# PEER layer on one core: the first chunk's experts gathered in two halves of heads

**Trace summary.** One profiled execution on the slowest core, in us unless ns is written; L12 is line 12 of the kernel. 1 busy time (PEld: TensorE's weight loads), 2 busy tenths in 40 slices (PEclk: granted clock), 3 DMA queues, 4 the chain that ended last, 5 costly groups with the idle time before them and its releaser, 6 DMA issues.

```text
span 3555.7 us, 28657 instructions
## 1 busy us (share of the span) xinstructions
PE 2583.1 (73%) x8934; PEld 1155.9 (33%) x8934; DVE 2119.9 (60%) x4655; ACT 768.3 (22%) x1823; POOL 2172.9 (61%) x2227
## 2 busy tenths in 40 slices
PE   7997845686777757886579677876777777744498
PEld 4774424223422332323232332233232423111122
DVE  4458589766666665556565766666556666555400
ACT  2227512022212221222112211222122212100111
POOL 6990026556666666666566665666666666666665
PEclk9999967797889878897789787987888788967799
DMA  8323239789999999999899998999999999999998
GB/s 275 109 81 122 77 135 358 299 305 349 366 369 347 378 359 357 344 375 336 341 363 363 367 369 343 341 373 367 355 351 369 340 371 354 373 366 378 358 369 327
DMA packets 327583, 1144.92 MB, mean 322 GB/s; under 512 B 46213, under 2 KB 49797, under 8 KB 325256
## 3 DMA queue, kind: packets, MB, share of 16 engines
q0 software_dynamic: 299520, 1090.65, 81.6%
q1 hardware_dynamic: 27914, 52.44, 4.2%
HBM read 1134.57 MB, written 8.39 MB: 321 GB/s over the span
## 4 chain that ended last, share of the span: by engine, by line
PE 36%; POOL 16%; issue 15%; DVE 13%; another core or an unknown queue 11%; DMA 5%; ACT 4%; DVEq 0%; SPq 0%; POOLq 0%; ACTq 0%
PE psum L1770 16%; POOL arena L530 16%; PE psum L1703 4%; DMA arena<-in_v,arena 3%; DVE arena L1331 3%; PE psum L1519 3%; PE psum L1638 2%; PE psum L1606 2%; PE psum L1497 1%; PE psum L1626 1%; DMA arena<-in_u,idx_u 1%; PE psum L1500 1%; PE psum L1645 1%; DVE arena L1212 1%
## 5 line engine op out<-in xcount | busy, mean ns | idle before, releaser
L1331 DVE CUSTOM_DVE_ANT_0 arena<-arena,psum 128x1024 f32<-128x1024 f32 x1024 | 1222.2, 1219 | 467.0 <-DMA arena<-in_u,idx_u 402.2
L1770 PE MATMUL psum<-arena 128*32 128x512 f32 x4096 | 1250.6, 656 | 244.5 <-DMA arena<-in_v,arena 196.2
L530 POOL DMA_INDIRECT arena<-in_u,idx_u x1024 | 968.3, 946 | 626.3 <-issue 299.0
L530 POOL DMA_INDIRECT arena<-in_v,arena x1024 | 977.8, 955 | 550.6 <-issue 257.4
L1770 PEld LDWEIGHTS psum<-arena 128*32 128x32 f32 x4096 | 334.3, 116 | 1092.1 <-issue 1012.0
L821 ACT ACTIVATE arena<-arena 128x32 f32<-128x32 f32 x1024 | 282.8, 315 | 1379.1 <-PE psum L1770 661.3
L1626 PE MATMUL psum<-ident,arena 128*128 128x128 f32 x560 | 119.9, 343 | 300.2 <-issue 205.0
L1703 PE MATMUL psum<-wbig,arena 128*128 128x512 f32 x512 | 246.2, 633 | 16.4 <-issue 15.3
L1638 PE MATMUL psum<-arena,v 128*64 128x128 f32 x1120 | 219.3, 381 | 26.4 <-ACT arena L744 19.0
L1638 PEld LDWEIGHTS psum<-arena,v 128*64 128x64 f32 x1120 | 203.4, 204 | 46.7 <-ACT arena L744 33.5
L1606 PE MATMUL psum<-kT,arena 64*128 64x512 f32 (+1 forms) x384 | 176.3, 598 | 46.4 <-ACT arena L733 25.9
(11 more groups left out here) (241 smaller groups left out, 2124.4 us busy)
## 6 DMA issues: line engine op xcount, KB each, us to landing
arena<-in_w_mod POOLq DMA_DIRECT2D x32, 512.0 KB, 4.2
arena<-in_u,idx_u POOLq DMA_INDIRECT x1024
arena<-in_v,arena POOLq DMA_INDIRECT x1024
wbig<-in_wq SPq DMA_DIRECT2D x1, 7168.0 KB, 21.4
arena<-in_xin SPq DMA_DIRECT2D x5, 1024.0 KB, 7.4
arena<-in_w_mod SPq DMA_DIRECT2D x2, 2048.0 KB, 10.6
wbig<-in_w_mod SPq DMA_DIRECT2D x2, 2048.0 KB, 20.5
arena<-in_xin SPq DMA_DIRECT2D x8, 512.0 KB
```

What stands on the lines that cost most here:

```text
L530: pool.indirect_dma_start(ring[:, r, :], None, t[table], bass.IndirectOffsetOnAxis(idx[:, j:j + 1], 0)).then_inc(got[r], 16)
L1331: V.tensor_tensor_reduce(ring[:, r, :], ring[:, r, :], hx_cur, 1.0, 0.0, ALU.mult, ALU.add, act_[:, j:j + 1]).then_inc(S["u_used"], 1)
L1770: ins = M(bank(4 + b)[QP * q:QP * q + QP, :], lhsT=sel[:, j % SELS, :], rhs=ring[:, r, 512 * b:512 * b + 512], start=(i == 0), stop=(i == ...
```

**Timings so far.**

| what | value |
|---|---|
| median of 3 runs | 3551.57 us |
| the profiled execution | 3557.48 us, span 3555.7 us |
| PE busy | 2583.1 us (73%) |
| DVE busy | 2119.9 us (60%) |
| ACT busy | 768.3 us (22%) |
| POOL busy | 2172.9 us (61%) |
| gathers (software queue) | 1090.65 MB, 81.6% of 16 engines' span |
| granted TensorE clock, mean | 0.844 |

**Reference program.**

```python
def one(xc):                                   # 128 tokens
    q = (xc @ wq).reshape(PEER_CHUNK, PEER_HEADS, 2, PEER_DKEY // 2)
    s = jnp.einsum('nhpd,hpkd->nhpk', q, subkeys).astype(jnp.float32)
    s1, i1 = lax.top_k(s[:, :, 0], PEER_TOPK)
    s2, i2 = lax.top_k(s[:, :, 1], PEER_TOPK)
    cand_s = (s1[..., :, None] + s2[..., None, :]).reshape(PEER_CHUNK, PEER_HEADS, PEER_TOPK * PEER_TOPK)
    cand_i = (i1[..., :, None] * PEER_NKEYS + i2[..., None, :]).reshape(PEER_CHUNK, PEER_HEADS, PEER_TOPK * PEER_TOPK)
    top_s, pos = lax.top_k(cand_s, PEER_TOPK)
    idx = jnp.take_along_axis(cand_i, pos, axis=-1)
    g = jax.nn.softmax(top_s, axis=-1).astype(xc.dtype)
    act = jax.nn.gelu(jnp.einsum('nhkd,nd->nhk', u[idx], xc))
    return jnp.einsum('nhk,nhkd->nd', g * act, v[idx])
...
x_mid = x + g1 * rmsnorm(mix_x, g_post_mix[l])
hx2 = modulate(rmsnorm(x_mid, g_pre_ffn[l]), sh2, sc2)
ffn_x = peer(hx2, peer_wq[l], peer_subkeys[l], peer_u[l], peer_v[l])
x = x_mid + g2 * rmsnorm(ffn_x, g_post_ffn[l])
```

**Change tried.** Slots are ordered by head, so slots 0 to 63 are the first four heads. The first chunk is now done as U of 64 slots, V of the first four heads for all 128 tokens, U of the other 64 slots, V of the other four heads. A V gather of the first chunk brings 64 experts of each of two tokens instead of 128 experts of one, so that there are still 128 of them; indices and weights are transposed in halves for this, and the selecting matrix has two ones. Attention of the second chunk, which ran beside U of the first, now runs beside V of the first half, with one bank for its transposes instead of two. The post stage of the second chunk runs beside the second half of U. Of the second half's V gathers 42 (FIRST_LEAD) come ahead of the second chunk's U, then one after each 6 U (FIRST_RUN), and the last one behind. Places in the ring are now looked up in one list. The core of the diff:

```diff
+FIRST_LEAD, FIRST_RUN = 42, 6
...
+        order = [("u", 0, j) for j in range(HALF_SLOTS)] + [("v", 0, j) for j in range(HALF_SLOTS)]
+        order += [("u", 0, j) for j in range(HALF_SLOTS, SLOTS)]
+        order += [("v", 0, j) for j in range(HALF_SLOTS, HALF_SLOTS + FIRST_LEAD)]
+        for j in range(SLOTS):
+            order.append(("u", 1, j))
+            if j % FIRST_RUN == FIRST_RUN - 1:
+                order.append(("v", 0, HALF_SLOTS + FIRST_LEAD + j // FIRST_RUN))
+        order += [("v", 0, j) for j in range(HALF_SLOTS + FIRST_LEAD + SLOTS // FIRST_RUN, SLOTS)]
+        for c in range(1, NX - 1):
+            order += [("v", c, j) for j in range(LEAD)]
+            for b in range(0, SLOTS - TAIL - LEAD, RUN):
+                order += [("u", c + 1, j) for j in range(2 * b, 2 * b + 2 * RUN)]
+                order += [("v", c, j) for j in range(LEAD + b, LEAD + b + RUN)]
+            order += [("v", c, j) for j in range(SLOTS - TAIL, SLOTS)]
+        order += [("v", NX - 1, j) for j in range(SLOTS)]
+        place = {which: i for i, which in enumerate(order)}
+
+        def landed(eng, kind, c, j):
+
+            i = place[kind, c, j]
+            eng.wait_ge(got[i % RING], 16 * (i // RING + 1))
+            return i % RING
...
             def v_gather(c, j):
...
+                if c == 0:
+                    gather("v", idx_v[1 - j // HALF_SLOTS], token(j % HALF_SLOTS), i % RING)
                 else:
-                    j = 2 * RUN * (n // (3 * RUN)) + n % (3 * RUN)
-                    pool.wait_ge(S["u_used"], c * SLOTS + (SLOTS + j + 1))
-
-            def mixed_gathers(c):
-
-                for b in range(0, SLOTS - TAIL - LEAD, RUN):
-                    for j in range(2 * b, 2 * b + 2 * RUN):
-                        u_gather(c + 1, j)
-                    for j in range(LEAD + b, LEAD + b + RUN):
-                        v_gather(c, j)
-                for j in range(SLOTS - TAIL, SLOTS):
-                    v_gather(c, j)
-
-            def lead_gathers(c):
-
-                for j in range(LEAD):
-                    v_gather(c, j)
-
-            for j in range(SLOTS):
-                u_gather(0, j)
-            lead_gathers(0)
-            for c in range(NX - 1):
-                mixed_gathers(c)
-                lead_gathers(c + 1)
-            for j in range(LEAD, SLOTS):
-                v_gather(NX - 1, j)
+                    gather("v", idx_v[c % 2], token(j), i % RING)
+
+            for i, (kind, c, j) in enumerate(order):
+                if kind == "u":
+                    u_gather(i, c, j)
+                else:
+                    v_gather(i, c, j)
...
+            def move_first(u):
+
+                src = bank(6 if u else 4)[:, 0:P]
+                act.wait_ge(S["wT_ready"], u + 1)
+                if u:
+                    act.wait_ge(S["v_used"], HALF_SLOTS)
+                ch.step(A(wT[0:64, :], src[0:64, :], ACT.Copy))
+                ch.link(A(wT[64:P, :].rearrange(by_token, q=QUADS)[:, :, 0:16],
+                          src[64:P, :].rearrange(by_token, q=QUADS)[:, :, 16:QP], ACT.Copy))
+                act.sem_inc(S["wT_moved"], 1)
+
             def columns(c, lo, hi):
 
                 for j in range(lo, hi):
-                    i, n = j // QUADS, QP * (j % QUADS) + j // QUADS
+                    i = j % (SLOTS if c else HALF_SLOTS) // QUADS
+                    n = QP * (j % QUADS) + i
...
-            attention(1, True, none)
+            act.wait_ge(S["hot_made"], 3)
+            gelu_first(0)
+            move_first(0)
+            made = [0]
+
+            def cols(b):
+
+                hi = min(2 * b // RUN * RUN + COLS_AHEAD, HALF_SLOTS)
+                columns(0, made[0], hi)
+                made[0] = max(made[0], hi)
+
+            cols(0)
+            attention(1, False, cols)
+            cols(SLOTS)
             post(1, none)
-            act.wait_ge(S["hot_made"], 1)
-            gelu(0)
-            move_weights(0)
-            columns(0, 0, LEAD)
+            gelu_first(1)
+            move_first(1)
+            columns(0, HALF_SLOTS, HALF_SLOTS + FIRST_LEAD)
             gates(1)
             for k in range(NX - 2):
-                made = [LEAD]
+                made = [LEAD if k else HALF_SLOTS + FIRST_LEAD]
 
                 def cols(b):
 
-                    hi = min(LEAD + b // RUN * RUN + COLS_AHEAD, SLOTS)
+                    if k:
+                        hi = min(LEAD + b // RUN * RUN + COLS_AHEAD, SLOTS)
+                    else:
+                        hi = min(HALF_SLOTS + FIRST_LEAD + b // 3 + COLS_AHEAD, SLOTS)
...
+            def turn_first():
+
+                dve.wait_ge(S["idxT_ready"], 1)
+                for u in range(2):
+                    src = bank(2)[:, u * P:u * P + P]
+                    ch.step(V.tensor_copy(idx_v[1 - u][0:64, :], src[0:64, :]))
+                    ch.step(V.tensor_copy(idx_v[1 - u][64:P, :].rearrange("p (q i) -> p q i", q=QUADS)[:, :, 0:16],
+                                          src[64:P, :].rearrange("p (q i) -> p q i", q=QUADS)[:, :, 16:QP]))
+                ch.sync()
+                dve.sem_inc(S["idxT_copied"], 1)
...
-            turn_indices(0)
+            turn_first()
             gates(0)
             fill = filler(0)
-            attention(1, fill, IN_FIRST)
+            fill(HALF_SLOTS)
+            weights_first(0)
+            attention(1, none, IN_FIRST)
             post(1, fill)
             fill(SLOTS)
-            weights(0)
-            copy(hx_cur, hx_new)
+            weights_first(1)
             copy(xm_next, xm_new)
             dve.sem_inc(S["xm_moved"], 1)
             route(1, lambda: None)
+            dve.wait_ge(S["wT_moved"], 2)
+            copy(hx_cur, hx_new)
             turn_indices(1)
             for k in range(NX - 2):
                 fill = filler(k + 1)
...
+            def turn_weights_first(u):
+
+                pe.wait_ge(S["w_ready"], u + 1)
+                for i in range(2):
+                    ins = M(bank(6 if u else 4)[64 * i:64 * i + 64, 0:P],
+                            lhsT=wt[:, HALF_SLOTS * u:HALF_SLOTS * u + HALF_SLOTS], rhs=ident[:, :],
+                            start=True, stop=True)
+                ins.then_inc(S["wT_ready"], 1)
+
+            def turn_indices_first():
+
+                pe.wait_ge(S["idx_ready"], 2)
+                for u in range(2):
+                    for i in range(2):
+                        ins = M(bank(2)[64 * i:64 * i + 64, u * P:u * P + P],
+                                lhsT=idxf[:, HALF_SLOTS * u:HALF_SLOTS * u + HALF_SLOTS], rhs=ident[:, :],
+                                start=True, stop=True)
+                ins.then_inc(S["idxT_ready"], 1)
...
-            attention(1, True, none)
+            turn_indices_first()
+            turn_weights_first(0)
+            pe.wait_ge(S["wT_moved"], 1)
+            done = [0]
+
+            def fill(b):
+
+                hi = min(2 * b // RUN * RUN, HALF_SLOTS)
+                v_slots(0, done[0], hi)
+                done[0] = max(done[0], hi)
+
+            attention(1, False, fill)
+            fill(SLOTS)
             post(1, none)
-            turn_weights(0)
-            v_slots(0, 0, TURN)
+            turn_weights_first(1)
+            v_slots(0, HALF_SLOTS, HALF_SLOTS + FIRST_LEAD)
             turn_indices(1)
-            v_slots(0, TURN, LEAD)
             for k in range(NX - 2):
-                done = [LEAD]
+                done = [LEAD if k else HALF_SLOTS + FIRST_LEAD]
 
                 def fill(b):
 
-                    hi = min(LEAD + b // RUN * RUN, SLOTS)
+                    if k:
+                        hi = min(LEAD + b // RUN * RUN, SLOTS)
+                    else:
+                        hi = min(HALF_SLOTS + FIRST_LEAD + b // 3, SLOTS)
                     v_slots(k, done[0], hi)
                     done[0] = max(done[0], hi)
```

More of the change, by code:

```diff
@@ L134, in layer @@
         lruk = sb("lruk", [P, 2 * LF])
-        ARENA = 30200
+        ARENA = 30264
         arena = sb("arena", [P, ARENA])
@@ L228, in layer @@
         hot = view(2 * QP)
+        hot2 = view(2 * QP)
         wT = view(P)
@@ L316, in layer @@
             "v_opened", "u_used", "v_used",
-            "gelu_in", "gelu_tanh", "w_ready", "wT_ready", "sel_ready", "ffn_ready", "ffn_sq", "ffn_var",
+            "gelu_in", "gelu_tanh", "w_ready", "wT_ready", "wT_moved", "sel_ready", "ffn_ready", "ffn_sq", "ffn_var",
             "ffn_sd", "ffn_out",  "out_ready", "out_stored")}
@@ L527, in _ @@
             nc.gpsimd.memset(hot[:, QP - 1:QP], 1.0).then_inc(S["hot_made"], 1)
+            ch.link(nc.gpsimd.memset(hot2, 0.0))
+            for u in range(2):
+                nc.gpsimd.memset(hot2[64 * u:64 * u + 64, QP - 1 + 16 * u:QP + 16 * u], 1.0).then_inc(S["hot_made"], 1)
             def gather(table, idx, j, r):
@@ L531, in gather, with freed, u_gather @@
```

(52 more changed lines are left out.)

**Predicted.** Gathers were taken to bound the kernel from about 740 us on. A gain of 0 to 5 us and a new 21 us hole, less 5, summed to about +11: 3562 us, range 3528 to 3598.

**Outcome.** The kernel now needs 0.78% more time.

The changed kernel took 3586.09 us, the median of 5 runs (3572.62 to 3597.33), against 3550.53 us for the kernel before, run beside it (3537.34 to 3566.55). The ratio on record is 1.0078, 95% interval 1.0041 to 1.0115: slower, by about 28 us (15 to 41). The forecast was 3562 us.

What follows compares the result with a forecast made beforehand.

Steps and rivals of the forecast that it cites:

- the gathers bound the kernel and only early holes can be won: From about 740 us the gathers bound the kernel; only holes ahead of that can be won, 32 us at most.
- the holes would move and not go: Behind the second half of U: V of the second half opens near 821 us, 92 later; 0 to 5 us won.
- attention between V slots takes 13 us a head: Second chunk's attention on PE: about 13 us a head, 8 of its own plus 8 V slots at 0.5 to 1.
- The hole behind routing: Second chunk's routing takes 83 us; 42 gathers and buffers cover 62: a new hole of 21 us, less 5.
- The strongest way to the other side: Post stage ends 25 to 30 us sooner, U with few V keeps the queue full: about 3530 us; no separate chance.

**Why the prediction was right in direction and short in size.**

The forecast was 3562 us with a chance of 0.39 for slower by over 0.5%, as a sum of +11 us. The kernel took 3586.09 us, by the ratio 0.78% or about 28 us more than before, inside the range of 3528 to 3598.

**The main cause.** The change took the second chunk's attention from beside the first U slots, where it was nearly free (the DMA share was 0.95 to 0.97 at 540-600), and put it in TensorE's queue between V slots, behind half of U. Its first row maximum came 95 us later (614 in place of 519 us), and it took 125 us in place of 89; the post stage and V of the second half then came behind it. With the halves and the two-token gathers kept and attention put back under U (with its two banks, and the post stage beside V), the kernel took 1.0031 of before in place of 1.0078: 17 of the 28 us. The same move in a variant with 60 V slots ahead of the second chunk's U gave 1.0063 in place of 1.0111. The rest is the other half of the same idea: all V slots of the first four heads are used up early and are missing as cover for the DMA later. With 16 of the 64 held back behind the second half of U, the kernel with attention under U took 0.9984 of before in place of 1.0031. That edit also lets U end and routing begin earlier, and the two were not separated. The gathers of two tokens are not the cause, as that last kernel has them too.

**That the gathers bound the kernel and only early holes can be won: right.** In all six variants the gathers issued by 1300 us (509 to 560) go with the measured time. The forecast took 1.47 us for a gather at 348 GB/s; 0.53 MB at that rate are 1.53 us, and between V's opening and the second chunk's last U slot the kernel before needed 1.49, so the slip is small. The Trainium skill's page "Perfetto Trace Analysis" (Engine Utilization, Roofline) puts the limit of a single core's 16 DMA engines at about 435 GB/s. The trace agrees: the fullest stretches of 20 us show 420 GB/s, the usual ones 350 to 375.

**That the holes would move and not go: right in kind, but it cost time.** The forecast was that the post stage (projection, norms, router queries and scores) would still end late and let V of the second half open near 821 us, with 0 to 5 us won. It opened at 847.5, or at 834.5 when the later first U slot of that execution (519.7 in place of 506.7) is taken off. So it opened 105 us later than before, with 94 us of gathers done in between: 11 us lost in place of up to 5 won. VectorE waited 12.3 us there for a tanh behind the post stage on ScalarE.

**That attention between V slots takes 13 us a head: the step that failed.** It took 16.2, counted from the first scores to the last product. The forecast added TensorE's own 8 us and 8 V slots of 0.5 to 1 us. It left out that each head crosses TensorE, ScalarE and VectorE several times and that every crossing waits behind V slots or their weight columns in two in-order queues. Attention alone, with two banks, took 7.1 us a head, and 15.6 between V slots when both are counted from the first row maximum to the last product, so V slots and the single bank cost 8.5 a head. The bank has a small part in it: from a head's normalisation to its product it takes 3.5 us with two banks, 4.2 with one and no V slot between, and 14.7 with one and V slots between. 8 heads at 3.2 us more than forecast are 26 us; the post stage gave back 13 (109 us from the last product to V, in place of 122). That leaves the 13 us by which V opened too late.

**The hole behind routing: smaller than forecast, and wrong in cure.** The forecast was 21 us less 5, since 42 V and 11 buffers cover 62 of 83 us. From V's opening to the second chunk's last U slot the kernel took 278 us; before it was 352.5, with 57 more gathers to do by then, worth 84. So about 9 us were lost there, in place of 16. The two terms measured, 11 and 9, make 20 us in this pair of executions (17 to the end of the kernel, from the first U slot), where the forecast had -5 and 16; the ratio of all runs says 28, 15 to 41. So the forecast was slower for one of two reasons only, the hole, which it put too large; the larger loss, by the late opening, it had as a small gain. That the direction and the range came out right is in part luck. And the cause of the hole is not the number 42. With 60 V ahead the share at 900-920 went from 0.79 to 0.97, a hole of 0.21 opened at 1060-1080, and the kernel took 1.0111 of before. Holding 16 V back won time, and moving V that was left did not.

**The strongest way to the other side: half right.** It was that the post stage would end 25 to 30 us sooner and U with few V would keep the DMA full, for 3530 us. The post stage ended 13 us sooner; the DMA share fell to 0.79 to 0.85 in several stretches of that U stage. What kept the post stage long are two ScalarE waits of 27.8 and 35.2 us, 63 of its 109 us, for which the trace names no engine.

**What to carry to other kernels.**

Work that passes between several engines and fits into idle time where it stands should not be moved into the queue of an engine that has to alternate with other work: every hand-over then waits for that work (7.1 us a head alone, 11 beside U slots, 15.6 between V slots). When a fixed pool of transfers covers serial stages, count what is left of it at every later stage before spending some early; here, closing one hole with it opened another. And a hole that is due to a late stage moves with the stage: shorten or advance the stage.

**What the runs showed of the hardware.**

- The softmax chain over three engines is short when nothing stands between: with the second chunk's attention alone on the engines, 6.38 us from one head's row maximum to the next, with TensorE granted 1.00 (2.4 GHz) at 620-640 us.
- GpSimd's issue order is a hard order: a gather that waits for a buffer holds all behind it, in the changed kernel 94.9 us in sum between 480 and 1150 us for buffers that TensorE had not freed (50.8 before). The Trainium skill's page "DMA: Bandwidth & Descriptors" (Anatomy of one DMA) says that a semaphore wait happens on the issuing sequencer, before dispatch; the trace agrees, as it shows these waits as idle time of GpSimd ahead of the gather.
- ScalarE showed long waits in the post stage for which the trace names no engine, in the changed kernel 27.8 and 35.2 us; for the second the copy's input was complete at 808.3 us and it ran at 836.4. In the kernel before there are three, of 26.0, 21.7 and 20.0 us; the 23.80 us that TensorE seemed to wait for nothing end right behind the copy that had the first of them (631.63 and 631.69). With 60 V ahead of the second chunk's U they stand in the third chunk's stage as well (23.6, 25.5 and 18.7 us) and make the new holes. With V slots between TensorE's matmuls (attention under U) the longest wait of ScalarE in the second chunk's post stage was 7.2 us. With 16 V held back it was 47.1 us, 701 to 748, behind the last V slot that stood there; it cost nothing, as U ran until 774.6. V slots between do not rule such waits out: the third chunk's post stage has some in the kernel before, and a wait of 18.0 us. Their cause is open; no run was made for it.
